# Streaming encoder: shift and scale read out pair by pair, and the first input unit accumulated chunk by chunk

## What was changed

- The 32 modulation blocks are still taken in the order shift c, scale c. Each pair now gets a bank of its own (4 and 7 in turn); VectorE reads the pair out, derives that chunk's scale, and norms the chunk in all three tiles; ScalarE applies scale and shift in chunk order instead of tile order.
- After pair c TensorE adds chunk c-1 to six sums that stay open in banks 0, 1, 2, 3, 5 and 6 (gate and value of unit 0 in three tiles): six matmuls a chunk. The last chunk is added after the last pair.
- The two weight blocks of unit 0 leave the ring and are loaded into a part of Z that is free then (`W0`), behind the first two ring loads.
- VectorE makes the convolution's diagonal weights and copies the cached rows after the unit's products instead of before, and waits there for the cached rows.

```diff
--- before.py
+++ after.py
@@ -29,6 +29,7 @@
 PIECES = [(0, 16), (16, 32), (32, 44)]
 NSTEP = 76
 MODB = 4
+PAIRB = (4, 7)
 STB = [5, 6, 7]
 TAIL = (1, 2, 0)
 VT_OF = [(0, 1, 2), (3, 4, 5, 6), (7, 8, 9)]
@@ -234,6 +235,7 @@
         o = 8 * TB[1][0] + 4 * 512
         self.IDF = Zf[:, o:o + 128]
         self.EB = Zf[:, o + 128:o + 384]
+        self.W0 = [Zm[:, lo:lo + 2048].rearrange("p (c f) -> p c f", f=128) for lo in (8 * TB[0][1], 16 * TB[2][0] + 8 * (T - TB[2][0]))]
         self.RB = Zf[:, o + 384:o + 416]
         self.EBB = Zm[:, 2 * o + 832:2 * o + 1088]
         self.RBH = Zm[:, 2 * o + 1088:2 * o + 1120]
@@ -309,7 +311,7 @@
                   "ov",
                   "pl",
                   "d_pv", "d_cn", "d_x0", "d_x1", "d_x2", "d_cf", "d_cc", "d_bt", "d_bl", "d_ak",
-                  "d_us", "d_f0", "d_ks", "d_out",
+                  "d_us", "d_f0", "d_ks", "d_out", "w0g", "w0a",
                   "rs0", "rs1", "rs2", "sh0", "sh1",
                   "xs0", "xs1", "xs2", "xs3", "xs4", "xs5",
                   "xt0", "xt1", "xt2", "xt3", "xt4", "xt5",
@@ -358,7 +360,7 @@
         for c in range(NCH):
             mod([(0, c), (0, 16 + c)])
         for c in range(NCH):
-            for k in (1, 0):
+            for k in (1, 0) if c else ():
                 L.append((("in", c, k), self.w_in[c, k], 2048))
             mod(self.mods_in(c))
         mod(self.mods_ln())
@@ -648,14 +650,36 @@
                 h.wait_ge(*S["sq"](("x0", c, t)))
                 stat("x0", c, t, b - a, self.SQ[self.note(("sq", "x0", c, t))][:, 0:b - a])
         h.wait_ge(*S["zz"]("scb"))
+        first = {("g", t): t for t in range(3)}
+        first.update({("a", t): (3, 5, 6)[t] for t in range(3)})
+        freed = lambda name, t: (S["sg"], (0, t)) if name == "g" else (S["u"], ("u", 0, t) if t < 2 else ("us", 0))
+
+        def first_unit(c):
+            for t, (a, b) in enumerate(TB):
+                h.wait_ge(*S["hn"](("n0", c, t)))
+                for name, kk in (("g", 1), ("a", 0)):
+                    if c == 0:
+                        take((name, 0, t), freed(name, t), first[name, t])
+                        h.wait_ge(*S["w0" + name]("w0"))
+                    x = h.matmul(PS[first[name, t]][:, 0:b - a], lhsT=self.W0[kk][:, c, :], rhs=self.H[t][:, c, :],
+                                 start=(c == 0), stop=(c == NCH - 1))
+                    if c == NCH - 1:
+                        x.then_inc(*mm.up((name, 0, t)))
+
+        for c in range(NCH):
+            bank = PAIRB[c % 2]
+            take(("pair", c), (S["modv"], ("pair", c)), bank)
+            for kk, jc in enumerate((c, NCH + c)):
+                k, wt = weight(("mod", 0, jc))
+                acc(("mod", 0, jc), PS[bank][:, 3 * kk:3 * kk + 3], [(wt[:, i, :], self.SCB[:, i, :]) for i in range(NCH)])
+                self.notes["last", k] = ("mod", 0, jc)
+            if c:
+                first_unit(c - 1)
+        first_unit(NCH - 1)
         take(("mods",), (S["modv"], ("evac", 1, 80, 96)), MODB)
-        for c in range(NCH):
-            mod([(0, c), (0, 16 + c)])
         use([0, 1, 2, 3, 5, 6, 7])
         for c in range(NCH):
-            for t, (a, b) in enumerate(TB):
-                if c == 0:
-                    h.wait_ge(*S["hn"](("n0", NCH - 1, t)))
+            for t, (a, b) in enumerate(TB if c else ()):
                 for name, kk, freed in (("g", 1, (S["sg"], (c, t))), ("a", 0, (S["u"], ("u", c, t) if t < 2 else ("us", c)))):
                     k, wt = weight(("in", c, kk))
                     bi = take((name, c, t), freed)
@@ -828,6 +852,8 @@
 
         def affine(ph, t, c, a, b, kd, kb):
             h.wait_ge(*S["tn"]((ph, t, c)))
+            if ph == "n0":
+                h.wait_ge(*S["modv"](("der0", c)))
             for lo, hi, s in seqs(a, b):
                 o = TB[t][0]
                 x = h.activation(out=self.H[t][:, c, lo - o:hi - o], in_=self.TNR[t][:, c % 4, lo - o:hi - o], func=AF.Identity,
@@ -940,10 +966,9 @@
                 buf = next_sq("x0", c, t, ("st", "x0", c, t))
                 h.activation(out=buf[:, 0:b - a], in_=self.X[t][:, c, :], func=AF.Square).then_inc(*sq.up(("x0", c, t)))
             root("x0", t, a, b)
-        h.wait_ge(*S["modv"](("der", 0, 0)))
         h.wait_ge(*S["d_bt"]("bt"))
-        for t, (a, b) in enumerate(TB):
-            for c in range(NCH):
+        for c in range(NCH):
+            for t, (a, b) in enumerate(TB):
                 affine("n0", t, c, a, b, 0, 0)
 
         def conv_out(c):
@@ -1268,14 +1293,21 @@
         h.wait_ge(*bt("rbd"))
         h.tensor_copy(out=self.RBL[0:32, :], in_=self.RB[0:32, :]).then_inc(*bt.up("rbl"))
         h.tensor_copy(out=self.IDB[:, :], in_=self.IDF[:, :]).then_inc(*bt.up("idb"))
-        evac_mod(0, 0, 32)
-        derive(0, 1, 0, 0, False)
-        for t, (a, b) in enumerate(TB):
-            h.wait_ge(*S["root"](("x0", t)))
-            for c in range(NCH):
+        for c in range(NCH):
+            o = PVO["bmod"] + c
+            h.wait_ge(*mm(("mod", 0, NCH + c)))
+            h.tensor_tensor(out=self.MODT[:, 0:32, :].rearrange("p (k c) s -> p k c s", k=2)[:, :, c, :],
+                            in0=PS[PAIRB[c % 2]][:, 0:6].rearrange("p (k s) -> p k s", k=2),
+                            in1=self.PV[:, o:o + 32].rearrange("p (k c) -> p k c", k=2)[:, :, 0:1].broadcast_to([128, 2, 3]), op=ALU.add
+                            ).then_inc(*S["modv"].up(("pair", c)))
+            h.wait_ge(*S["modv"](("pair", c)))
+            h.tensor_scalar(out=self.DER[:, 0, c, :], in0=self.MODT[:, NCH + c, :], scalar1=1.0, scalar2=self.pvc("gnorm", c),
+                            op0=ALU.add, op1=ALU.mult).then_inc(*S["modv"].up(("der0", c)))
+            for t, (a, b) in enumerate(TB):
+                if c == 0:
+                    h.wait_ge(*S["root"](("x0", t)))
                 normed("n0", t, c, a, b)
         u = S["u"]
-        h.wait_ge(*S["d_cc"]("cc"))
         for i in range(2):
             x = h.memset(self.UB[i][:, UW - 2:UW], 0.0)
         x.then_inc(*u.up("tail"))
@@ -1285,10 +1317,6 @@
             if c >= 2:
                 h.wait_ge(*S[f"sh{c % 2}"](c - 2))
                 h.wait_ge(*mm(("cv", c - 2, 2)))
-            h.tensor_tensor(out=self.DG[c % 2].rearrange("p (k f) -> p k f", k=32),
-                            in0=self.I4.unsqueeze(1).broadcast_to([128, 32, 32]),
-                            in1=self.WD[:, c, :].unsqueeze(2).broadcast_to([128, 32, 32]), op=ALU.mult).then_inc(*S["dg"].up(c))
-            h.tensor_copy(out=samp[:, :, 0:30], in_=self.CCONV[:, c, :, :])
             for t, (a, b) in enumerate(TB):
                 bank = PS[self.note(("bank", ("a", c, t)))]
                 sig = self.SIG[(c * 3 + t) % 2]
@@ -1301,6 +1329,12 @@
                     h.wait_ge(*u(("u", c, 0)))
                     h.tensor_scalar(out=U[:, 30 + 194:30 + 224], in0=U[:, 30 + 194:30 + 224], scalar1=self.pvc("hm", 0), scalar2=None,
                                     op0=ALU.mult).then_inc(*u.up(("hm", c)))
+            if c == 0:
+                h.wait_ge(*S["d_cc"]("cc"))
+            h.tensor_tensor(out=self.DG[c % 2].rearrange("p (k f) -> p k f", k=32),
+                            in0=self.I4.unsqueeze(1).broadcast_to([128, 32, 32]),
+                            in1=self.WD[:, c, :].unsqueeze(2).broadcast_to([128, 32, 32]), op=ALU.mult).then_inc(*S["dg"].up(c))
+            h.tensor_copy(out=samp[:, :, 0:30], in_=self.CCONV[:, c, :, :])
             ps3 = bank[:, 320:384].rearrange("p (s t) -> p s t", s=2)
             sg3 = sig[:, 320:384].rearrange("p (s t) -> p s t", s=2)
             h.scalar_tensor_tensor(out=samp[:, :, 30:62], in0=ps3, scalar=self.pvc("cbin", c), in1=sg3, op0=ALU.add, op1=ALU.mult
@@ -1433,6 +1467,9 @@
 
         h.memset(self.ONES[:, :], 1.0).then_inc(*pl.up("ones"))
         h.memset(self.HAL[:, 2 * NJ, :], 0.0).then_inc(*pl.up("hal"))
+        loads_to(1)
+        for k, name in ((1, "w0g"), (0, "w0a")):
+            h.dma_start(out=self.W0[k], in_=self.w_in[0, k].rearrange("p (c f) -> p c f", f=128)).then_inc(*S[name].up("w0", 16))
         loads_to(self.plan_ix["q", 6])
         h.wait_ge(*S["rs0"]("e2"))
         h.wait_ge(*S["rs1"]("e2"))
```

## What the kernel has to compute

```python
sh1, sc1, ga1, sh2, sc2, ga2 = jnp.split(jax.nn.silu(c) @ w_mod[i] + b_mod[i], 6, axis=-1)
h = modulate(rmsnorm(x, g_norm[i, 0]), sh1, sc1)       # rmsnorm(x) * (1 + sc1) + sh1
# conformer_conv (layer 0)
a, g = jnp.split(h @ w_in + b_in, 2, axis=-1)
u = a * jax.nn.sigmoid(g)
y, new_past = causal_dwconv(u, past, w_dw, b_dw)       # 31 taps
y = jax.nn.silu(layernorm(y, ln_g, ln_b))
return y @ w_out + b_out, new_past
```

## The kernel as it stood

| | us |
|---|---|
| time, median of 3 runs (lowest to highest) | 3975.46 (3961.82 to 4025.05) |
| the profiled execution's own time | 3949.38 |
| its span on the slowest core (core 1) | 3947.7 |
| spans of the eight cores | 3919.1 to 3947.7 |
| TensorE matmul busy | 3420.6 (87%) |
| VectorE busy | 1339.5 (34%) |
| ScalarE busy | 1179.4 (30%) |
| last of the 32 modulation blocks begins on TensorE | 165.8 after the start |
| input unit 1 begins on TensorE | 215.4 after the start |

### Profiler output for the unedited kernel

How to read it: one execution, slowest core, us unless ns; L and a number is a source line. 1 busy time by engine, 2 the same in 40 slices (tenths; PEclk the granted TensorE clock), 3 DMA queues, 4 the chain that set the end, 5 groups by cost and what they waited for, 6 DMA issues and landing times.

```text
span 3947.7 us, 63114 instructions; the slowest of 8 cores (3919.1 to 3947.7 us)
## 1 busy us (share of the span) xinstructions
PE 3420.6 (87%) x23640; PEld 1910.3 (48%) x23640; DVE 1339.5 (34%) x2660; ACT 1179.4 (30%) x3316; POOL 293.4 (7%) x569
## 2 busy tenths in 40 slices
PE   4289987866999999999997697779759999999995
PEld 3145543432555555555554353335426566665563
DVE  0221114154444444410004308771454444440005
ACT  3321116454222222211114426663552222221111
POOL 0100010000101010101110000000000000000000
PEclk8599998987999999999998795558879999999997
DMA  7968882364666666655557540002634454443446
GB/s 190 158 129 163 169 167 38 69 179 106 102 102 103 101 103 101 104 98 102 102 99 191 144 75 1 1 1 49 167 89 82 80 91 77 90 82 63 74 74 191
DMA packets 155594, 405.51 MB, mean 103 GB/s; under 512 B 18496, under 2 KB 57760, under 8 KB 155040
## 3 DMA queue, kind: packets, MB, share of 16 engines
q0 software_dynamic: 79584, 283.41, 41.8%
q1 hardware_dynamic: 75712, 118.06, 10.1%
HBM read 620.52 MB, written 42.21 MB: 168 GB/s over the span
## 4 chain that ended last, share of the span: by engine, by line
PE 76%; ACT 7%; DVE 6%; DMA 6%; issue 4%; SPq 0%; DVEq 0%; ACTq 0%; POOL 0%; POOLq 0%
PE ps L494 71%; ACT H L833 2%; DMA WT<-w_mod 2%; DMA Z<-rs 2%; DVE X L1154 2%; PE ps L619 2%; ACT X L1076 1%; PE ps L753 1%; DVE X L1380 1%; PE ps L752 1%; DVE X L1383 1%; DMA Z<-xin 1%; DVE Z L1148 1%; PE ps L738 1%; DVE X L1162 1%
## 5 line engine op out<-in xcount | busy, mean ns | idle before, releaser
L494 PE MATMUL ps<-H,WT 128*128 128x384 bf16 (+4 forms) x11616 | 2005.6, 335 | 178.6 <-ACT H L833 168.2
L494 PEld LDWEIGHTS ps<-H,WT 128*128 128x128 bf16 x11616 | 1114.5, 99 | 1035.0 <-issue 217.6
L494 PE MATMUL ps<-X,WT 128*128 128x384 bf16 (+3 forms) x2688 | 465.2, 331 | 0.0
L494 PE MATMUL ps<-Z,WT 128*128 128x384 bf16 (+3 forms) x2304 | 427.8, 340 | 23.3 <-ACT Z L998 16.3
L494 PEld LDWEIGHTS ps<-X,WT 128*128 128x128 bf16 x2688 | 256.8, 98 | 193.0
L494 PEld LDWEIGHTS ps<-Z,WT 128*128 128x128 bf16 x2304 | 223.1, 99 | 200.9 <-issue 35.5
L842 ACT ACTIVATE H<-ps 128x384 bf16<-128x384 f32 (+3 forms) x96 | 47.9, 499 | 630.9 <-PE ps L494 630.9
L1432 POOL DMA_DIRECT2D WT<-w_up x176 | 93.1, 529 | 1366.9 <-PE ps L494 1366.9
L1154 DVE SCALAR_TENSOR_TENSOR X<-H,DER,ST 128x32 f32<-128x32 bf16 (+4 forms) x160 | 66.9, 453 | 376.0 <-ACT ST L827 376.0
L888 ACT ACTIVATE X<-X 128x386 f32<-128x386 f32 (+3 forms) x156 | 83.4, 535 | 347.6 <-DVE X L1216 347.5
L833 ACT ACTIVATE H<-Z,MODT,DER 128x32 bf16<-128x32 f32 (+5 forms) x320 | 157.2, 581 | 91.3 <-DVE Z L1148 91.3
(11 more groups left out here) (131 smaller groups left out, 2755.5 us busy)
## 6 DMA issues: line engine op xcount, KB each, us to landing
WT<-w_mod POOLq DMA_DIRECT2D x192, 512.0 KB, 8.9
WT<-w_up POOLq DMA_DIRECT2D x176, 512.0 KB, 5.3
WT<-w_down POOLq DMA_DIRECT2D x64, 512.0 KB, 8.6
X<-X SPq DMA_DIRECT2D x256, 85.6 KB, 7.2
WT<-w_in POOLq DMA_DIRECT2D x32, 512.0 KB, 11.1
rs<-X SPq DMA_DIRECT2D x3, 4096.0 KB, 12.6
WT<-w_down POOLq DMA_DIRECT2D x32, 384.0 KB, 7.0
Z<-rs SPq DMA_DIRECT2D x48, 256.0 KB, 6.3
```

Of the source, the lines that this page charges most:

```text
L494: x = h.matmul(out, lhsT=l, rhs=r, start=(first and i == 0), stop=(last and i == n - 1))
```

## A guess before measuring

The prediction took the first 244 us as bound by weight DMA, then norm and affine, the rest by TensorE. It summed 40 us gained, load and clock charges and a possibly vanishing break to minus 35 to 44: 3930 us from 3975, range 3900 to 3965.

## Measured

About level: a run takes 0.47% less time than it did.

The changed kernel takes 3941.61 us (median of 5 runs, 3936.85 to 3945.2), the kernel before 3975.46 us (median of 5 runs, 3954.98 to 4263.46). The ratio is 0.9953, 95% interval 0.9937 to 0.9969. By it the time before is some 3960 us, and the change takes 19 us off it (12 to 25): faster, within 2%. The difference of the two medians, 34 us, is not the gain. The forecast was 35 to 44 us less, 3930 us.

The account below looks back on a forecast made before the run.

Parts of the forecast that it names:

- norm, affine and unit 0 go under the weight transfers: First 244 us: this work fits under pairs of about 6 us DMA; unit 1 starts near 175 instead of 215.36, 40 us off.
- The feared way to a slower kernel: Head: TensorE waits for the affine between pairs, ring runs dry; some 6.5 us x 16, end near 4037 us; no separate chance.
- the two extra weight loads are free: Head: the two extra loads of W0 fall where DMA is busy 0.73 of the time; charged 0 to 6 us.
- unit 1 begins at half clock: Start of unit 1: half clock after a thin stretch, granted 0.52; costs 2 to 3 us.
- The break before unit 2: Before unit 2: the 3.43 us break may vanish, since the ring no longer stands full.
- the sum: Whole kernel: minus 35 to 44 us in all.
- the rest, called bound by TensorE: After the first 244 us: the rest of the kernel, bound by TensorE, keeps its time.

## Review

### Why the gain was half of the forecast

**Right: norm, affine and unit 0 go under the weight transfers.** The forecast put the start of unit 1 near 175 us instead of 215.36. It began at 174.96 on the profiled core, and at 177.6 instead of 214.3 as the median of the cores: 36.7 us earlier. The transfers still set the pace: two modulation blocks came every 6 us, and beside them ScalarE's 2.6 us a chunk, VectorE's 1.7 us and TensorE's six matmuls (2.35 us together) found room. The feared way to a slower kernel, TensorE standing for the affine between all pairs, did not come: up to 170 us TensorE waited for the affine twice, 1.2 us in all, and 35.1 us for modulation blocks.

**Right, as far as it can be seen: the two extra weight loads are free.** The forecast charged them 0 to 6 us. The DMA share from 50 to 75 us rose from 0.73 to 0.98. The last modulation block of the head began, as the median of the cores, at 164.6 before, and at 167.0 and 163.7 in two profiles of the changed kernel; with the two loads in the ring, run beside the second of these, it was 164.4.

**Right: unit 1 begins at half clock.** It took 20.1 us instead of 17.9 (forecast 2 to 3 us). The break before unit 2 vanished, as the forecast thought it might.

**Wrong: the sum stopped at the start of unit 1 and took for granted that the rest, called bound by TensorE, keeps its time.** The main cause of the gain missing at the head is a second chain, beside TensorE's, which ends 11 us after TensorE is ready for what hangs on it. The convolution's cached rows can be loaded only when tile 0 of the input has been normed, so they were issued at 167.8 us, with six weight blocks under way, and landed 16.8 us later; VectorE stood 11.05 us for them, and 1.6 us after their landing the first of sixteen row copies was issued. The sixteen were issued one every 0.6 us (10.4 us), and the last had landed after 8.9 us. That makes 167.8 + 16.8 + 1.6 + 10.4 + 8.9 = 205.5, and the first convolution, which reads the copies, began at 205.9. Before the change the rows were loaded beside the 40 us of affine and nobody waited for them, and the copies ran beside unit 1: the first convolution waited 0.6 us (median of the cores). In the changed kernel TensorE was done with unit 1 first and stood 11.1 us, 10.5 more than before, and after the break the first convolution took 6.4 us instead of 4.7, at a granted clock of 0.77 from 205 to 215 us.

The head adds up by the medians: 36.7 for the start of unit 1, minus 2.2 for its half clock, minus 10.5 for the wait, minus 1.7 for the slow convolution, plus 1.8 because unit 2 comes sooner after convolution 0 and at full clock: 24.1, where the traces have 24.6 at the end of unit 2. The whole kernel gained 19 us (12 to 25). The 6 us between the two lie within the interval; but the profiles show that the later stages take some of a head start back, which is a second part of the same wrong step; why they do is open (see below).

**Wrong: the forecast's own addition.** Its terms are 40 us gained, 0 to 6 us charged for the two loads, 2 to 3 us for the half clock, and a break of up to 3.4 us that may vanish. They add up to 31 to 41 us, not 35 to 44, and 3930 us is 45 us below 3975. In the same way sixteen times 6.5 us is 104 us, and the 4037 us named as the price of the feared case also counts some 42 us of gain that it does not mention. The measured 3941.61 us lies within the forecast's 3900 to 3965 us, but by luck: the 3975 us it started from lies 15 us above the some 3960 us that the ratio gives for the kernel before.

**How the chain is shown.** With the open sums taken out, the two weight blocks back in the ring and unit 0 run after the last chunk, unit 1 began 14.4 us later than in the changed kernel, yet the first convolution only 2.7 us later (206.9 against 204.2), unit 2 ended 0.8 us later, and the ratio to before was 0.9940 (0.9923 to 0.9958) where the changed kernel beside it had 0.9943. So the six open sums and the two loads outside the ring bring nothing that can be measured; what that kernel keeps, the readout by pairs with the norm behind it and VectorE's reordered work, brings the gain. With chunk 0's cached rows loaded at the start instead, the copies were issued 10 us earlier, the wait fell from 11.1 to 4.6 us, and unit 2 ended 6 us earlier. With seven modulation blocks moved out of the way and the rows still late, VectorE still waited 10.7 us for the rows, the copies took 10.5 us to issue, and TensorE's wait stayed at 12 us although the copies landed in 6.0 us each. With both, the wait was 4.7 us and unit 2 ended 10 us earlier than in the changed kernel. The chain is thus shown for the head. That it also costs the whole kernel its missing time is not shown: the ratios of the two kernels with early rows, 0.9939 (0.9918 to 0.9961) and 0.9940 (0.9918 to 0.9963), are no better than the changed kernel's 0.9943. The 10.4 us of issue were read from the traces and not varied: no run used fewer copies or a second engine to issue them.

The Trainium skill, "DMA: Bandwidth & Descriptors", section "Queues, rings and completion order", says that each DMA engine takes the queues it has work for in turn, a packet at a time. It fits that copies issued with seven weight blocks under way landed in 12.7 us, and in 6.8 with three. The Trainium skill, same page, "Anatomy of one DMA", gives about 2.0 us plus bytes over 436 GB/s for one transfer through the software queue; an estimate from it for the 480 KB of cached rows is 3.1 us. The 16.8 us measured here, on the other queue and with DMA at 1.02 to 1.04 share, are five times that, and the measurement decides.

**Open.** How much of a head start the three later sublayer edges (where one sublayer ends and the next norms its input) take back. By the issue times of the same weight block, 24.5 us at unit 2 had become 3.0 near the end in one profile of the changed kernel, and 28.3 had become 21.4 in another. Without the open sums 27.4 became 20.9, with early rows 34.4 became 14.4, and with early rows and late blocks a lead of 38.2 at the end of unit 2 became 17.5. So 10 us more at the head left nothing more at the end. No experiment was made on it.

### What to carry over

When a change takes a long stretch off the busiest engine's line, ask of every other input of the next stages when it will be there: name its issue, its queue, its landing, and what waits on it in turn. Here a load of 480 KB that nobody had waited for became the head of a 38 us chain, from 167.8 to 205.9 us, and a third of the gain at the head went to it (36.7 us at the start of unit 1, 24.6 at the end of unit 2). And follow the gain to the end of the kernel: the head's 24.6 to 38 us left at most 21.4 near the end. And the part of a change that only moves matmuls out of a line that ends up waiting anyway brings nothing; try the simpler half by itself.

### What was not expected of the hardware

- A run of sixteen row copies (85.6 KB each) was as long as its issue plus one landing: 10 us to issue at 0.59 us each in every run, and 6.0 to 12.7 us (medians) to land. With fewer weight blocks under way only the second part shrank.
- A load of 480 KB issued while six 512 KB weight blocks were under way landed after 16.8 us; with four under way, in the kernel before, after 12.7 us.
- TensorE busy for 46 of 80 us, in short bursts between transfers, was granted no more clock than when it was busy for 17.56 us of them (0.54 against 0.52, the lower level being 1.2 GHz). After 11 us of standing, the first convolution took 6.4 us; in the kernel before, where TensorE had stood at most 1.24 us, 4.72.
